# A hybrid encoder step on one core: embedding tiles, last loads, state stores and expert loads put in another order

## The chip, the core and the metric

The kernel runs on one core of a Trainium2 chip. The core has a matmul engine (TensorE, PE in the profile), a vector engine (VectorE, DVE), an activation engine (ScalarE, ACT), a general engine (GpSimd, POOL) and a queue processor (SyncE, SP) that here issues most of the transfers. ScalarE and GpSimd issue transfers too, each on a queue of its own; sixteen DMA engines serve all queues. The time is that of one launch on the device, in microseconds (us); lower is better.

## The reference

One inference step of a one-layer encoder, for a prompt of 1024 frames and eight streams of 16 new frames each (1152 rows of 1024 numbers, nine tiles of 128 rows; tile 8 holds the streams):

```python
h = rmsnorm(x); z = h @ w_in      # columns: q_a k_a v_a | q_b k_b v_b g_b | gate_a gate_b
A = band_softmax_attention(q_a, k_a, v_a, rel_bias)       # own chunk and 8 chunks of 64 before
B, state = retention(rope(q_b), rope(k_b), v_b, state)    # per-head decay, chunkwise
m = sigmoid(gate_a) * (A @ w_proj_a) + sigmoid(gate_b) * (silu(g_b) * norm(B) @ w_proj_b)
x = x + m @ w_out
x = x + hier_moe(rmsnorm(x))      # best of 4 groups, best 2 of its 8 experts, SwiGLU
x = x + (p @ w_ple_proj) * sigmoid(rmsnorm(x) @ w_ple_gate)
y = rmsnorm(x)
```

Outputs are y, the new keys and values of branch A and the retention states, for the prompt and for the streams. The streams' attention reads 256 cached keys and values each.

## The kernel before

Every large product is done in three passes (`split_product`): both factors are split into a high part that the multiplier takes exactly and a low part, and x_hi*w_hi, x_hi*w_lo and x_lo*w_hi are summed. So each weight needs a copy (high, mostly ScalarE) and a subtraction (low, DVE or GpSimd) ahead of its use. The program of each engine is written out by hand, with semaphore waits; nothing reorders it. `Counter` and `DmaCounter` are semaphores with a head start ("credit") that one engine has to give before waits for turns -1 and -2 can pass.

The stages, in order:

1. `stage_a` normalizes the nine tiles, transposed, and forms q, k and v of branch A with `project`. It stores the split tiles (`hx`) and sums of their halves (`sx`) for later.
2. `stage_c` (prompt attention), `stage_r` (retention, then its sample part) and `stage_s` (sample attention) run while the other columns of `z` are formed by `Hosted`. It does these products by a seven-product scheme on halves: forms "11", "21", "T2", "T3", "T1", "T4", "22", whose weights T1 to T4 are differences made in `mix`. Its slabs (three matmuls each) are dealt over slots (`SLOTS`); a unit is four slabs; for each slot there are `products` on TensorE, `evicts` and `splits_lo` on DVE (in `stage_c` GpSimd does `splits_lo` and `mix`), `splits_hi` on ScalarE, and `sync` (loads and stores of units) on SP. The slots of the sample part of retention are SLOT_S to SLOT_S + 7, with 4, 12, 8, 8, 4, 4, 4, 12 slabs. In `stage_c`, slots 0 to 3 have 8 slabs; the first form takes 20 slabs, so the second form ("21") begins with slab 20 in slot 2, and its four low parts come from GpSimd behind all sixteen subtractions of `mix`.
3. `stage_merge` and `stage_d` combine the branches, apply `w_out` and compute the routing logits.
4. `stage_e` turns logits into routing: `counted` (matmuls that count the tokens of each expert), `sel_ready` (selection matrices), the ids' products (18 small matmuls that place tokens in expert blocks), `ids_ready`. Between these TensorE forms the embedding `p @ w_ple_proj`, tile by tile (`embedded(t)`, 12 matmuls each); ScalarE's `evict(t)` copies it out in two halves and stores it to `emb_scratch`. GpSimd gathers the rows of expert blocks 0 and 1.
5. `stage_f` does the 32 expert blocks. `rows(e)` transposes the gathered rows, `product(0..2)` are gate, up and down. Weights of expert e + 2 are loaded when those of e have been used. ScalarE's turn 0 waits, ahead of the first SiLU (line 2850), for all embedding stores. The loads of the first two experts (`c.first_experts`: gate0, up0, down0, gate1, up1, down1, 2 MB each) are issued in `stage_d` (two) and `stage_e` (four).
6. `stage_g` is for overfull experts. `stage_h` gathers each tile's two expert rows, adds them, and applies the embedding, whose gate weights `w_ple` are loaded and split at the end of `stage_f` (`ple_hi` on ScalarE).

Around the change: in `stage_a`'s last tile SP issues the first hosted loads, q loads of the next stage and the weights "11", "12", "22", "21" between its stores. In `stage_r` SP's last acts are four state stores (`states(1, range(4))`), and its first act in `stage_s` is `s.credit(sp)`. TensorE's first act in `stage_s` is to wait for the last state rounds (`r_out`) and for cached keys, and to transpose them (`keys(0)`, line 1772).

## Time and profile before

| | us |
|---|---|
| median of 3 runs | 1908.8 |
| lowest, highest | 1905.3, 1910.64 |
| the profiled execution's own time | 1907.15 |
| its span (first to last instruction) | 1905.3 |
| TensorE busy in the span | 1810.3 (95%) |
| DVE busy | 1281.1 (67%) |
| ScalarE busy | 838.8 (44%) |
| GpSimd busy | 421.4 (22%) |
| granted TensorE clock, mean | 0.978 of full |
| read from and written to DRAM | 431.78 MB, 105.25 MB |

The profile is of one execution. Its span is 1.85 us shorter than that execution's time, the part around the first and last instruction. An engine can be busy and still not be at its peak; the clock of TensorE has two levels, 1.2 and 2.4 GHz, and the granted clock says what share of the higher one a stretch had.

### The profile page before, as it was taken

To read this page: it belongs to the slowest core of one execution; us is meant where nothing else is said; L and a number is where in the kernel's file an instruction comes from. 1 tells how busy PE (TensorE), PEld (TensorE's weight loads), DVE (VectorE), ACT (ScalarE), POOL (GpSimd) and SP (SyncE) were. 2 spreads that over 40 slices of the span, in tenths; PEclk is the share of its full clock that TensorE was granted. 3 is DMA by queue.
4 is the path that set the end of the run, shared out by engine and by line. 5 is a ranking of instruction groups with operands and counts; after the bars stand their busy time and mean duration, and the time that the engine had idled before them with its cause. 6 is when DMAs were issued, how large, how long until landed. Compare 5 with 4: busy or idle time off the path is not lost. (4 is left out here: it accounts for less than half of the span.)

```text
span 1905.3 us, 26629 instructions
## 1 busy us (share of the span) xinstructions
PE 1810.3 (95%) x9302; PEld 1476.2 (77%) x9302; DVE 1281.1 (67%) x1662; ACT 838.8 (44%) x1052; POOL 421.4 (22%) x380
## 2 busy tenths in 40 slices
PE   6999999999999999899999997899999999999698
PEld 5887777777778876678888876788888888888486
DVE  5443566666677785566446336789889889888674
ACT  4221333434310110244222114677877777777442
POOL 1121554254253261002221002100000000000320
PEclk9999999999999999899999998899999999999799
DMA  8777788755868876895236329699999999998752
GB/s 261 258 271 276 250 288 289 259 165 185 275 239 295 299 269 226 298 382 210 100 120 219 126 100 387 248 404 398 392 409 394 394 402 399 396 402 326 265 192 78
DMA packets 142706, 530.91 MB, mean 279 GB/s; under 512 B 20624, under 2 KB 32024, under 8 KB 128024
## 3 DMA queue, kind: packets, MB, share of 16 engines
q1 hardware_dynamic: 132832, 503.66, 71.7%
q0 software_dynamic: 7200, 18.88, 2.8%
q10 hardware_dynamic: 2584, 7.21, 1.1%
q8 instruction: 52, 0.85, 0.2%
q14 instruction: 38, 0.31, 0.1%
HBM read 431.78 MB, written 105.25 MB: 282 GB/s over the span
## 5 line engine op out<-in xcount | busy, mean ns | idle before, releaser
L2889 DVE TENSOR_TENSOR expert_w_rounded<-arena,expert_w_rounded 128x2048 fp32r<-128x2048 f32 x126 | 283.1, 2289 | 37.3 <-ACT expert_w_rounded L2824 35.3
L161 PE MATMUL psum<-host_w_rounded,host_x_rounded 128*128 128x512 f32 x640 | 263.2, 411 | 17.7 <-issue 5.7
L163 PE MATMUL psum<-host_w_rounded,host_x_rounded 128*128 128x512 f32 x640 | 253.2, 396 | 0.0
L162 PE MATMUL psum<-host_w_rounded,host_x_rounded 128*128 128x512 f32 x640 | 253.1, 395 | 0.0
L162 PE MATMUL psum<-expert_w_rounded,expert_x_rounded 128*128 128x512 f32 x640 | 249.9, 391 | 0.0
L2824 ACT ACTIVATE expert_w_rounded<-arena 128x2048 fp32r<-128x2048 f32 x126 | 233.9, 1911 | 0.5 <-ACT arena L2543 0.5
L161 PE MATMUL psum<-expert_w_rounded,expert_x_rounded 128*128 128x512 f32 x504 | 202.0, 401 | 0.0
L163 PE MATMUL psum<-expert_w_rounded,expert_x_rounded 128*128 128x512 f32 x504 | 197.0, 391 | 0.0
L399 ACT ACTIVATE host_w_rounded<-arena 128x512 fp32r<-128x512 f32 x140 | 78.6, 619 | 235.4 <-PE psum L163 234.9
L161 PEld LDWEIGHTS psum<-host_w_rounded,host_x_rounded 128*128 128x128 f32 x640 | 122.6, 192 | 49.3 <-issue 18.7
L163 PEld LDWEIGHTS psum<-host_w_rounded,host_x_rounded 128*128 128x128 f32 x640 | 122.3, 191 | 26.9
L162 PEld LDWEIGHTS psum<-host_w_rounded,host_x_rounded 128*128 128x128 f32 x640 | 122.8, 192 | 23.0
L162 PEld LDWEIGHTS psum<-expert_w_rounded,expert_x_rounded 128*128 128x128 f32 x640 | 120.9, 189 | 23.4
L415 POOL TENSOR_TENSOR host_w_rounded<-arena,host_w_rounded 128x512 fp32r<-128x512 f32 x68 | 88.7, 1327 | 170.1 <-ACT host_w_rounded L399 170.1
L2824 ACT ACTIVATE first_gate_rounded<-arena 128x2048 fp32r<-128x2048 f32 x64 | 119.1, 1918 | 1.2 <-DMA arena<-w_down_e 1.2
L380 POOL TENSOR_TENSOR arena<-arena 128x512 f32<-128x512 f32 x80 | 106.1, 1358 | 38.5 <-DMA arena<-w_in 34.7
L2807 POOL COPY arena<-arena 128x1 int32 x30 | 13.3, 442 | 453.0 <-PE psum L2942 453.0
L161 PE MATMUL psum<-first_gate_rounded,expert_x_rounded 128*128 128x512 f32 x264 | 104.5, 396 | 7.5 <-DVE expert_x_rounded L2895 7.5
L163 PEld LDWEIGHTS psum<-expert_w_rounded,expert_x_rounded 128*128 128x128 f32 x504 | 94.6, 188 | 20.5
L161 PEld LDWEIGHTS psum<-expert_w_rounded,expert_x_rounded 128*128 128x128 f32 x504 | 95.2, 189 | 17.7
L163 PE MATMUL psum<-first_gate_rounded,expert_x_rounded 128*128 128x512 f32 x264 | 104.3, 395 | 0.0
L1117 ACT ACTIVATE arena<-psum 128x640 f32<-128x640 f32 (+4 forms) x64 | 36.6, 572 | 136.1 <-PE psum L1169 136.1
(311 smaller groups left out, 3795.4 us busy)
## 6 DMA issues: line engine op xcount, KB each, us to landing
arena<-w_gate_e SPq DMA_DIRECT2D x32, 2048.0 KB, 14.2
arena<-w_up_e SPq DMA_DIRECT2D x32, 2048.0 KB, 14.6
arena<-w_down_e SPq DMA_DIRECT2D x32, 2048.0 KB, 13.3
host_x_rounded<-hx_scratch SPq DMA_DIRECT2D x80, 512.0 KB, 5.0
host_x_rounded<-sx_scratch SPq DMA_DIRECT2D x80, 512.0 KB, 4.7
arena<-w_in SPq DMA_DIRECT2D x25, 1024.0 KB, 8.8
y_scratch<-arena SPq DMA_DIRECT2D x49, 512.0 KB, 12.0
z_scratch<-arena SPq DMA_DIRECT2D x90, 256.0 KB, 5.6
```

The costliest lines, as they stand in the source:

```text
L161: nc.tensor.matmul(out, x_hi, w_hi, start=first, stop=False)
L162: nc.tensor.matmul(out, x_hi, w_lo, start=False, stop=False)
L163: return nc.tensor.matmul(out, x_lo, w_hi, start=False, stop=last)
L380: op(raw[b[out]][:, k], raw[b[one]][:, k], raw[b[other]][:, k], ALU.subtract).then_inc(self.mixed, 1)
L399: self.c.nc.scalar.activation(self.high_x[q % 2][:, piece], self.raw[self.buffer[g][name]][:, piece], ACT.Copy).then_inc(self.hi_ready, 1)
L415: (op or self.c.nc.vector.tensor_tensor)(self.raw_x[out][:, piece], self.raw[n][:, piece], self.high_f[q % 2][:, piece], ALU.subtract).the ...
L1117: nc.scalar.activation(pT[:, h % 2, 0:nb, :].rearrange("p k n -> p (k n)"), pT_cols[:, 0:nb * P], ACT.Copy).then_inc(*pT_out.inc)
L2807: nc.gpsimd.tensor_copy(c.idx[:, b:b + 1], c.block_ids[:, ds(e, 1)]).then_inc(*idx_ready.inc)
L2824: nc.scalar.activation(c.exact(his[0 if last_down(n, e) else n][:, half, :]), halves[b][n][:, half, :], ACT.Copy).then_inc(*w_hi_ready[n].inc)
L2889: nc.vector.tensor_tensor(c.exact(raw), raw, c.high(his[0 if last_down(n, e) else n][:, half, :]), ALU.subtract).then_inc(*w_lo_ready[n].inc)
```

## The change

Six edits, all of order; no arithmetic is added or removed.

- First stage, last tile, SP: the q loads of the next stage go ahead of two of the four hosted activation loads, and the weight loads "22" and "21" behind the last stores.
- Retention to sample attention: the last hosted slot (SLOT_S + 7, 12 slabs) is done by TensorE after `keys(0)`, not before; DVE's evictions and low parts of slots SLOT_S + 6 and + 7 move into `stage_s`, around the copies of q; GpSimd gives the credit that SP gave; ScalarE waits for the store of `state_p` ahead of `keys(1)`.
- Routing: embedding tiles are dealt 0, 1 | counting | 2 to 6 | ids' products | 7, and tile 8 comes behind `rows(0, 0)` of the first expert. ScalarE evicts tile 7 behind the split of the first up weights and tile 8 behind the split of the first rows. TensorE's wait for tile 8's eviction moves behind the first gate product.
- Loads up1 and down1 are issued in `stage_f`, once the gather of block 1 has landed, not in `stage_e`.
- End of the experts, ScalarE: one of the four splits of `w_ple` goes between the two halves of the last eviction and three behind it; before, two went ahead of it and two behind.
- The first two loads of embedding tiles move into `stage_h`, behind the second gather of tile 0.

```diff
--- before.py
+++ after.py
@@ -781,23 +781,24 @@
                 sp.wait_ge(*hx_stored(PT - 2, 0))
                 sp.wait_ge(*proj_done(t, 1))
                 H.load_raw(sp, 0, "11")
-                for u in range(4):
-                    H.load(sp, u)
+                H.load(sp, 0)
+                H.load(sp, 1)
                 A.sums_stored(sp)
                 A.load_q(sp, 0)
                 A.load_q(sp, 1)
+                H.load(sp, 2)
+                H.load(sp, 3)
                 sp.wait_ge(*proj_done(t, 2))
                 H.load_raw(sp, 0, "12")
             sp.wait_ge(*k_out(t))
             sp.dma_start(row(c.o["k_all"], t), k).then_inc(*k_stored.inc(b))
-            if t == NT - 1:
-                sp.wait_ge(*proj_done(t, 3))
-                H.load_raw(sp, 0, "22")
-                H.load_raw(sp, 0, "21")
             sp.wait_ge(*v_out(t))
             sp.dma_start(row(c.o["v_all"], t), c.vA[:, t] if t < PT else c.vS).then_inc(*v_stored.inc(b))
             sp.wait_ge(*qT_out(t))
             sp.dma_start(row(c.qT, t), qT.rearrange("p f n -> p (f n)")).then_inc(*qT_stored.inc(b))
+        sp.wait_ge(*proj_done(NT - 1, 3))
+        H.load_raw(sp, 0, "22")
+        H.load_raw(sp, 0, "21")
 
     @block.scalar
     def _(act):
@@ -1479,8 +1480,6 @@
                     one = st[2 * j + par][:, h, :]
                     nc.vector.scalar_tensor_tensor(one, one, c.decay_sample[h], ps[:, banks[j], (h % 2) * DV:(h % 2 + 1) * DV],
                                                    ALU.mult, ALU.add).then_inc(round_out, 1)
-        hosted(SLOT_S + 6)
-        hosted(SLOT_S + 7)
 
     @block.scalar
     def _(act):
@@ -1581,7 +1580,6 @@
                                            start=True, stop=True)
             ins.then_inc(round_done, 1)
             H.products(pe, SLOT_S + 3 + r)
-        H.products(pe, SLOT_S + 7)
 
 
 def stage_s(c, block):
@@ -1615,8 +1613,6 @@
 
     @block.sync
     def _(sp):
-        s.credit(sp)
-
         def load_keys(n):
             sp.wait_ge(*kT_done(n - 2))
             R.load_keys(sp, n)
@@ -1657,12 +1653,15 @@
 
     @block.gpsimd
     def _(pool):
+        s.credit(pool)
         pool.wait_ge(r_out, r_all)
         nc.gpsimd.memset(cv[:, :, 2, :], 0.0).then_inc(values_padded, 1)
         F.ungated(pool)
 
     @block.vector
     def _(dve):
+        H.evicts(dve, SLOT_S + 6)
+        H.splits_lo(dve, SLOT_S + 6)
         dve.wait_ge(q_in, 16)
         dve.wait_ge(c.even_stored, 16 * DEC_B // 2)
         nc.vector.memset(qs, 0.0).then_inc(weights_padded, 1)
@@ -1672,6 +1671,8 @@
             rows = slice(64 * half, 64 * half + 64)
             dst = qs[rows].rearrange("p b (f two) x -> p f two b x", two=2)[:, :, half]
             nc.vector.tensor_copy(dst, qT[rows].rearrange("p f (b x) -> p f b x", b=DEC_B)).then_inc(qs_ready, 1)
+        H.evicts(dve, SLOT_S + 7)
+        H.splits_lo(dve, SLOT_S + 7)
         dve.wait_ge(c.bias_e_in, 16 * HA)
 
         def taken(n):
@@ -1736,6 +1737,7 @@
         keys(0)
         weights(0)
         H.splits_hi(act, slots(0)[0])
+        act.wait_ge(c.state_stored, 16)
         keys(1)
         weights(1)
         act.wait_ge(weights_padded, 2)
@@ -1812,6 +1814,7 @@
 
         pe.wait_ge(r_out, r_all)
         keys(0)
+        H.products(pe, SLOT_S + 7)
         pe.wait_ge(qs_ready, 2)
         scores(0)
         H.products(pe, slots(0)[0])
@@ -2524,7 +2527,7 @@
     @block.sync
     def _(sp):
         s.credit(sp)
-        for dst, src, sem in c.first_experts[2:]:
+        for dst, src, sem in c.first_experts[2:4]:
             sp.dma_start(dst, src.rearrange("(p k) n -> p k n", p=P)).then_inc(sem, 16)
 
     @block.scalar
@@ -2550,7 +2553,8 @@
             p_high(t)
         act.wait_ge(*exp_in(0))
         nc.scalar.activation(gexp, g4, ACT.Exp).then_inc(*gap_exp.inc)
-        for t in range(NT):
+        c.evict_embedding = evict
+        for t in range(NT - 2):
             if t == 2:
                 act.wait_ge(*gap_ready(0))
                 nc.scalar.activation(gap, gap, ACT.Exp).then_inc(*gap_exp.inc)
@@ -2596,15 +2600,15 @@
         rows = both.rearrange("p t e -> p (t e)")
         nc.tensor.matmul(ps[:, 0, 0:NT * NE], T["before"], rows, start=True, stop=True)
         nc.tensor.matmul(ps[:, 1, 0:NE * NT], T["ones"], both.rearrange("p t e -> p e t"), start=True, stop=True).then_inc(*counted.inc)
-        for t in range(2, NT - 3):
+        for t in range(2, NT - 2):
             embedded(t)
         for n in range(TOP * NT):
             if n % NT == 0:
                 pe.wait_ge(*sel_ready(0, n // NT + 1))
             last = nc.tensor.matmul(ps[:, 2, 0:IDS], c.exact(at_slot[:, n, :]), c.exact(at_block[:, n, :]), start=n == 0, stop=n == TOP * NT - 1)
         last.then_inc(*ids_done.inc)
-        for t in range(NT - 3, NT):
-            embedded(t)
+        embedded(NT - 2)
+        c.embed = embedded
 
     @block.vector
     def _(dve):
@@ -2794,10 +2798,11 @@
                     L.stage.credit(sp)
                     sp.wait_ge(*up_done(e))
                     L.load_x(sp, 0)
+        sp.wait_ge(*g_in(1, 1))
+        for dst, src, sem in c.first_experts[4:]:
+            sp.dma_start(dst, src.rearrange("(p k) n -> p k n", p=P)).then_inc(sem, 16)
         turns(sp, turn, last=4)
         L.load_x(sp, 1)
-        for t in range(2):
-            L.load_emb(sp, t)
 
     @block.gpsimd
     def _(pool):
@@ -2854,11 +2859,6 @@
                 w_hi(2, e, b, 0)
                 w_hi(2, e, b, 1)
                 hidden_hi(e, last_hhT_hi)
-            if not new:
-                act.wait_ge(c.ple_in, 16 * (KD + 1))
-                act.wait_ge(*gate_done(NE - 1))
-                ple_hi(0)
-                ple_hi(1)
             if ahead:
                 w_hi(0, e + 1, 1 - b, 0)
                 w_hi(0, e + 1, 1 - b, 1)
@@ -2870,14 +2870,20 @@
                     act.wait_ge(*down_done(e - 1, h + 1))
                     act.wait_ge(*y_stored(e - 3, 1 - b))
                     nc.scalar.activation(y[:, 1 - b, h * BANK:(h + 1) * BANK], ps[:, 5 + h, :], ACT.Copy).then_inc(*y_out.inc)
+                    if not new and h == 0:
+                        act.wait_ge(c.ple_in, 16 * (KD + 1))
+                        act.wait_ge(*gate_done(NE - 1))
+                        ple_hi(0)
             if not new:
-                ple_hi(2)
-                ple_hi(3)
+                for n in range(1, 4):
+                    ple_hi(n)
 
         act.wait_ge(c.over_ready, 1)
         w_hi(1, 0, 0, 0)
         w_hi(1, 0, 0, 1)
+        c.evict_embedding(NT - 2)
         rows_hi(0)
+        c.evict_embedding(NT - 1)
         turns(act, turn)
 
     @block.vector
@@ -2968,6 +2974,8 @@
                 pe.wait_ge(*hg_lo_ready(e))
                 pe.wait_ge(*silu_out(e - 1))
                 product(0, e, b, ps[:, 0, :], hg, hg_hi, slice(0, DE), gate_done, his_by_slab[0])
+                if isinstance(e, int) and e == 0:
+                    pe.wait_ge(*c.embedded(NT - 1))
             if old and new:
                 hidden(e - 1)
             if new:
@@ -2984,8 +2992,8 @@
                 for h in range(2):
                     down(e - 1, 1 - b, h, last_hhT, last_hhT_hi, last_down_hi)
         pe.wait_ge(c.ids_ready, 1)
-        pe.wait_ge(*c.embedded(NT - 1))
         rows(0, 0)
+        c.embed(NT - 1)
         turns(pe, turn)
 
 
@@ -3126,6 +3134,9 @@
             sp.dma_start(row(c.o["y_all"], t), out[:, t % 2]).then_inc(*out_stored.inc(t % 2))
 
         s.credit(sp)
+        sp.wait_ge(*y2_in(0, 0))
+        for t in range(2):
+            L.load_emb(sp, t)
         for t in range(2, 5):
             load_x(t)
         for t in range(NT + 2):
```

## Rows read from the trace of the kernel before

**Rows 1.** The page: busy us, share of the span, instructions.
```profile
PE 1810.3 (95%) x9302; PEld 1476.2 (77%) x9302; DVE 1281.1 (67%) x1662; ACT 838.8 (44%) x1052; POOL 421.4 (22%) x380
```

**Rows 2.** TensorE's waits: line and releaser, us in total, times, longest.
```profile
PE psum L3308 <- DVE arena L3184: 14.7, 1, 14.7
```

**Rows 3.** Timeline, first stage to attention: start, us, engine, line, operation, [idle before].
```profile
177.54 0.94 SPq L342 DMA_DIRECT2D arena<-w_in  x2
...
183.60 15.21 POOL L380 TENSOR_TENSOR arena<-arena 128x512 f32<-128x512 f32 x12 [34.73 <-DMA arena<-w_in]
...
190.98 0.29 DVE L1078 SCALAR_TENSOR_TENSOR arena<-psum,arena 128x128 f32<-128x128 f32 x1 [9.14 <-DMA qT_scratch<-arena]
...
193.82 0.34 PE L1169 MATMUL psum<-arena 128*128 128x128 f32 x1 [3.97 <-DVE arena L1090]
...
203.96 7.50 POOL L415 TENSOR_TENSOR host_w_rounded<-arena,host_w_rounded 128x512 fp32r<-128x512 f32 x6
...
209.09 0.39 PE L161 MATMUL psum<-host_w_rounded,host_x_rounded 128*128 128x512 f32 x1
...
209.77 0.39 PE L161 MATMUL psum<-host_w_rounded,host_x_rounded 128*128 128x512 f32 x1
```

**Rows 4.** Timeline, retention to sample attention, SP and TensorE.
```profile
769.48 0.38 SPq L1230 DMA_DIRECT2D arena<-cache_k_a  x1
...
777.36 4.02 SPq L1300 DMA_DIRECT2D state_s<-arena  x4
...
782.48 1.94 PE L1772 MATMUL psum<-arena 128*128 128x128 f32 x8 [5.52 <-SPq L62]
...
786.44 6.45 SPq L1230 DMA_DIRECT2D arena<-cache_k_a  x2
...
787.71 0.63 PE L161 MATMUL psum<-host_w_rounded,host_x_rounded 128*128 128x512 f32 x1
...
788.99 0.63 PE L161 MATMUL psum<-host_w_rounded,host_x_rounded 128*128 128x512 f32 x1
...
794.26 1.04 PE L1772 MATMUL psum<-arena 128*128 128x128 f32 x8
```

**Rows 5.** Landing of the key load (line 1230) issued at 786.44.
```profile
DMA to landing us min/median/max: 5.9/5.9/5.9
```

**Rows 6.** Stretch 778 to 790: busy us by engine, clock, DMA share, GB/s.
```profile
778.00:790.00 12.00, 6.79 (x33) 5.29 (x34) 4.32 (x10) 2.33 (x5) 0.00 (x0) 0.63 1.00 321
```

**Rows 7.** Timeline, routing and first expert, three engines.
```profile
1172.08 3.15 PE L2604 MATMUL psum<-e_select_rounded 128*128 128x50 f32 x18 [2.52 <-DVE e_select_rounded L2667]
...
1176.76 1.22 POOL L2575 DMA_INDIRECT arena<-xn_scratch,arena  x1 [5.95 <-DVE arena L2680]
...
1193.18 0.79 PE L161 MATMUL psum<-first_gate_rounded,expert_x_rounded 128*128 128x512 f32 x1 [4.82 <-DVE expert_x_rounded L2895]
...
1201.00 0.60 ACT L2850 ACTIVATE arena<-psum 128x512 f32<-128x512 f32 x1 [7.41 <-PE psum L163]
...
1209.98 0.49 PE L161 MATMUL psum<-first_gate_rounded,expert_x_rounded 128*128 128x512 f32 x1 [2.69 <-DVE expert_x_rounded L2895]
```

**Rows 8.** Landing of the embedding stores (line 2545) issued at 1155.6 and 1158.4.
```profile
DMA to landing us min/median/max: 10.3/10.3/10.3
...
DMA to landing us min/median/max: 14.7/14.7/14.7
```

**Rows 9.** DMA queues, 1150 to 1175 (q1 SP, q10 ScalarE): packets, MB, share.
```profile
q1 hardware_dynamic: 639, 9.21, 87.0%
q10 hardware_dynamic: 373, 1.40, 13.7%
```

**Rows 10.** The chain that ended last, experts to last stage: start, us, what.
```profile
1769.50 0.59 ACT arena L2872
1770.17 3.01 DMA y_scratch<-arena
...
1775.34 6.13 DMA arena<-y_scratch,arena
```

## The prediction

> **What bounds the kernel now.** I read the page's busy times first, then TensorE's waits, then the order of time around each edit. TensorE is busy 95% of the span, 1810.3 of 1905.3 us [rows 1], so 95 us of pauses are all that a change of order can win, plus what the lower clock costs behind them. The costliest wait is 14.7 us ahead of the last stage's transposes [rows 2]. In the order of time stand 3.97 us [rows 3], 5.52 us [rows 4] and 2.52, 4.82 and 2.69 us [rows 7], all in places that the change touches. A pause has a tail. In [rows 4] a slab of three products takes 1.28 us after one (787.71 to 788.99, the 1.2 GHz level); in [rows 3] it takes 0.68 us (209.09 to 209.77, the 2.4 GHz level). So the prize looks like some 15 us of waits and their tails. The question at each place is what comes next once the wait is gone.
>
> **A, first stage to attention.** The change issues the last store of q ahead of the two 1 MB weight loads, and the q loads ahead of two of the four activation loads. DVE now starts attention at 190.98, when that store has landed [rows 3]. Both loads are issued at 177.54 and stand in front of it; moved behind, their 2 MB free it some 5 us earlier (the engines move about 0.4 MB per us when full), so DVE can start near 185, and TensorE's 3.97 us wait at 193.82 should go. What is late next is POOL. It starts its mixes when the "12" weights land, at 183.60, needs 15.21 + 5 us for sixteen of them, and only from 203.96 makes the low parts of the second form, six in 7.50 us, 1.25 each [rows 3]. The fourth is ready at 209.0, and TensorE began the slab that needs it at 209.77. The issue time of the "12" load, and the bytes ahead of it, do not change. Hence TensorE, however early, can gain 0.8 us at most here. ScalarE's split of "21" waits for a load that now lands about 1.3 us later; that makes the stretch before the POOL gate longer, but has 5 us of room. If the "22" load came more than a microsecond late, POOL's second mix (due near 188.7) would slip and I would lose up to 1 us. I take +0.5 (bounds -1 to +0.8). Nothing else is issued: the moved splits and loads are the same instructions.
>
> **B, retention to sample attention.** TensorE waits 5.52 us for a credit that SP gives only after its four state stores [rows 4]. The change lets POOL, idle there, give it; the transposes of the first keys then go ahead of the last 12 hosted slabs, and two evictions and their low parts on DVE move with them. Moving them past DVE's wait for the even state stores costs nothing, as SP passed that same wait by 769.48 [rows 4], before the first moved eviction is due; queued behind it are the memsets, the copies of q and then those evictions. ScalarE's new wait (state_p stored) has the second keys' copies behind it; that store is issued ahead of all eight hosted slots of this part, so it is covered; uncovered, it would add its landing, some 6 us. TensorE is then through both scores and the first softmax's transposes near 785 at full clock. Next in its order are keys 2. Their load stands in SP's queue behind the hosted loads of the last slot, which now end one key step later (1.04 us), behind four state stores (4.02 us from 777.36) and behind two value loads. Now it is issued at 786.44 and takes 5.9 us to land [rows 4, 5], at 792.3; TensorE used it at 794.26. SP loses its own 3 us of waiting, but the DMA engines were 1.00 busy from 778 to 790 [rows 6], so an earlier issue only lengthens the line: the landing goes by bytes and moves to 792 to 793.4. TensorE gains 1 to 2 us on 794.26, having idled some 8 us, and then runs keys 2 (1.94 instead of 1.04 us) and about three slabs (1.28 instead of 0.68) at 1.2 GHz: 2.1 to 2.5 us lost. I take -1.2, with bounds -2.3 (latest landing, longest tail) and +4 (the loads land 3.6 us after issue, as if the engines were free, and the wait is short).
>
> **C, routing to the first expert.** Moving embedding tile 6 ahead of the ids' products fills the 2.52 us wait before them [rows 7]; nine of the eighteen then run at full clock too, which brings the ids and the gather (1176.76) 0.7 us forward. Expert loads up1 and down1 leave this stretch, so the gather lands in about the 6.1 us of a gather in the last stage [rows 10], at 1182. TensorE idles near 5 us ahead of it, transposes at 1.2 GHz (1.9 us), and does tile 8 in the shadow of ScalarE's and DVE's splits of the rows (3.8 to 5.1 us). The first gate product starts at 1188.4 to 1189.2, not 1193.18 [rows 7], already at full clock, and ends 7 us earlier. That is the visible gain. What is late next is the activation of that product (1201.00 [rows 7]): ScalarE waits in front of it for all nine embedding stores. Tile 8 is now evicted last, at 1188.4 plus 1.1 (two copies of the shape that takes 0.59 in [rows 10]), so its store is issued near 1189.6. SP's new wait for the second gather releases up1 and down1, 4 MB, from about 1183.5, and the next gate load follows at 1194; behind that wait stand all of SP's expert loads, but none is needed before it lands. So the store runs against full queues. The first embedding store did so alone and took 10.3 us; the next, queued behind it, 14.7 [rows 8]. I take 10.3: the store lands at 1199.9, the activation runs at 1200.0. From there the chain of two weight splits on ScalarE and two on DVE, the hidden product and the rows is 8.98 us long (1201.00 to 1209.98), and TensorE waits for it as before, only longer. C gives +1.0; with the tile ending at the early end, +1.8. I take +1.3, bounds -4 (the store takes 15 us) and +7 (a store as quick as in quiet). In the stretch where stores and loads overlapped, ScalarE's queue moved 1.40 MB in 373 packets beside 9.21 MB in 639 on SP's [rows 9]. The Trainium skill (DMA: Bandwidth & Descriptors, "Queues, rings and completion order") says that each DMA engine takes turns between queues, a packet at a time. By equal turns of packets of 3.75 and 14.4 KB the store would get a fifth of the engines, and as an estimate land in 8.3 us; the rows' own division, 1.40 of 10.6 MB, is less, and the measured 10.3 us stands.
>
> **D, experts to the last stage.** ScalarE now does one of the four splits of the gate weights between the last two evictions instead of two ahead of both. The second ran at 1769.50 for 0.59 us and the store left at 1770.17 [rows 10], though TensorE's last product had ended at 1768.3; it can now run at 1768.4 and the store leave near 1769.15: 1.0 us. It lands in 3.01, and the gathers behind it took 6.13 with two embedding loads (1 MB) ahead of them; those now wait for the second gather. I give that 0.5 us. The third and fourth splits end about 1 us later; DVE's low parts end near 1777.8, ahead of the gathers. Behind the new wait stand the embedding loads, used 20 us later, and the x loads, which wait for the same rows anyway. D is +1.5 (0.8 to 2.0).
>
> **Sum.** 0.5 - 1.2 + 1.3 + 1.5 = 2.1 us. The profiled execution took 1907.15 us, 1.85 more than its span; by its own time it would become 1905.0. The median shown is 1908.8, so I predict 1906.7.
>
> **Rivals.** (1) Forecast, chance 0.50: each removed wait is followed at once by a later gate. (2) The last embedding store lands within 4 us, like one in a quiet stretch, and C keeps 7 us: 2.1 + 5.7 gives 1901.0. For it: the visible 7 us; against it: [rows 8, 9]. Chance 0.15. (3) The keys' load is not bound by bytes and B keeps 4 us: 2.1 + 5.2 gives 1901.5. For it, only that the engines moved 321 GB/s there, not 400 [rows 6]. Chance 0.11. (4) Queues take turns by packets and the store takes 8.3 us: C gains 2 us more, 1904.7; chance 0.12. The Trainium skill's page named above is the rule behind this one. (5) Slower: the store behind up1, down1 and the next gate load takes as long as the queued one, 14.7 us. Landing at 1204.3 it puts the activation 3.3 us later than now, 4.6 us from my C, and the sum becomes -2.5: 1911.3. It decides from a landing time of 12.4 us, where the sum is zero. Chance 0.12, of which about half with B or A at its bad end too.
>
> **How the numbers follow.** About 0.3%, 5.7 us, is what a measurement of this kernel can tell from no change. Rivals 2 and 3 pass it (0.26, and a little from mixtures); of rival 5 a third. So faster 0.27, same 0.67, slower 0.06. The range 1900.0 to 1911.5 reaches over rivals 2, 3 and 4 and just takes in 5; the likeliest case alone is 1903.5 to 1909.
>
> **What would show it.** In the changed trace: DVE's first attention row near 185 but POOL's low parts still from 204, with TensorE waiting for POOL near 205 (A); the first keys' transposes near 769, then a wait of 6 to 8 us for the cached keys with a granted clock of half behind it (B); the first gate product near 1189 less the shift, its activation waiting for an embedding store, and TensorE idle 7 to 8 us ahead of the second gate product (C); the last y store 1 us after the last product (D). It is wrong if that store lands quickly, if keys 2 are there at 787, or if POOL's mixes start well before 183.

## The result, and the profile after

Over 20 executions of each, before took 1905.85 us (median) and the changed kernel 1910.73 us: ratio 1.0023, interval 1.0015 to 1.0031. It is slower by 0.23%, 4.4 to 4.9 us; the forecast was 2.1 us faster. (The forecast of 1906.7 us started from a median of 1908.8 over three runs of before, 3 us above the median over 20; so the measured 1910.73 us is compared here by its difference from before.) The profiled execution of after has a span of 1913.3 us, 8.0 more than the one of before. That pair exaggerates: executions of one kernel lie up to 10 us apart, and the experiments below say which part of the 8 us belongs to the change.

The page of the profile after, busy us (answers [rows 1]), and TensorE's waits (line and releaser, us in total, times, longest; the first answers [rows 2]):

```profile
PE 1806.7 (94%) x9302; PEld 1472.6 (77%) x9302; DVE 1281.1 (67%) x1662; ACT 838.2 (44%) x1052; POOL 421.4 (22%) x380
```

```profile
PE psum L3319 <- DVE arena L3195: 13.6, 1, 13.6
PE psum L161 <- DVE expert_x_rounded L2901: 11.4, 1, 11.4
...
PE psum L1774 <- DMA arena<-cache_k_a: 8.5, 1, 8.5
...
PE psum L161 <- ACT arena L3274: 3.0, 1, 3.0
PE psum L2948 <- issue: 3.0, 1, 3.0
```

The old waits for a credit [rows 4] and for the ids' selection [rows 7] are gone, and three longer ones stand at or near the same places: 8.5 us for the second cached keys, 11.4 us for the second gate product (before 2.69 there), 3.05 us in the last stage where before had 1.79.

**A.** Timeline of after, first stage to attention (answers [rows 3]):

```profile
181.05 1.45 SPq L342 DMA_DIRECT2D arena<-w_in  x2
...
185.09 15.23 POOL L380 TENSOR_TENSOR arena<-arena 128x512 f32<-128x512 f32 x12 [34.40 <-DMA arena<-w_in]
...
187.19 0.29 DVE L1079 SCALAR_TENSOR_TENSOR arena<-psum,arena 128x128 f32<-128x128 f32 x1 [3.53 <-DMA qT_scratch<-arena]
...
190.21 0.33 PE L1170 MATMUL psum<-arena 128*128 128x128 f32 x1 [2.28 <-DVE arena L1091]
...
193.75 0.45 PE L1170 MATMUL psum<-arena 128*128 128x128 f32 x1 [2.61 <-ACT arena L1118]
...
205.44 7.48 POOL L415 TENSOR_TENSOR host_w_rounded<-arena,host_w_rounded 128x512 fp32r<-128x512 f32 x6
```

DVE starts 3.8 us earlier (5.6 if the 1.8 us by which this execution was late before the edit are taken off). POOL still starts when the "12" weights land and makes the low parts of the second form from 205.4, and TensorE waits for it four times there, 1.4 us together. TensorE's old wait of 3.97 us [rows 3] has not gone: 2.28 us for DVE and 2.61 us for ScalarE stand in its place.

**B.** Timeline of after, retention to sample attention, TensorE and SP (answers [rows 4]), and the landing of the key loads issued at 790.60 (answers [rows 5]):

```profile
772.86 1.09 PE L1774 MATMUL psum<-arena 128*128 128x128 f32 x8
...
782.55 4.05 SPq L1301 DMA_DIRECT2D state_s<-arena  x4
...
786.78 1.18 SPq L1627 DMA_DIRECT2D arena<-cache_v_a  x1
...
790.60 0.95 SPq L1231 DMA_DIRECT2D arena<-cache_k_a  x2
...
797.13 1.97 PE L1774 MATMUL psum<-arena 128*128 128x128 f32 x8 [8.53 <-DMA arena<-cache_k_a]
...
800.17 0.63 PE L161 MATMUL psum<-host_w_rounded,host_x_rounded 128*128 128x512 f32 x1
801.45 0.63 PE L161 MATMUL psum<-host_w_rounded,host_x_rounded 128*128 128x512 f32 x1
```

```profile
DMA to landing us min/median/max: 6.5/6.9/7.3
```

TensorE transposes the first keys 9.6 us earlier than in before, waits 8.53 us for the load of the second ones, and the slabs behind them run at the 1.2 GHz level (1.28 us each).

**C.** Timeline of after, ScalarE and SP around the first gate product, and the landing of the last embedding store (issued at 1194.34):

```profile
1190.65 0.33 SPq L2803 DMA_DIRECT2D arena<-w_up_e  x1
...
1193.03 0.39 PE L161 MATMUL psum<-first_gate_rounded,expert_x_rounded 128*128 128x512 f32 x1
...
1194.34 0.33 ACTq L2548 DMA_DIRECT2D emb_scratch<-arena  x1
...
1206.08 1.28 ACT L2855 ACT_TABLE_LOAD   x1 [11.77 <-DMA emb_scratch<-arena]
1207.37 0.60 ACT L2855 ACTIVATE arena<-psum 128x512 f32<-128x512 f32 x1
...
1216.32 0.79 PE L161 MATMUL psum<-first_gate_rounded,expert_x_rounded 128*128 128x512 f32 x1 [11.37 <-DVE expert_x_rounded L2901]
```

```profile
DMA to landing us min/median/max: 11.6/11.6/11.6
```

The store lands 11.6 us after its issue, and then comes something the prediction did not have: a load of ScalarE's function table, 1.28 us, ahead of the activation. In the trace of before the same load lay under the first gate product and ended 7.4 us ahead of the activation at 1201.00 [rows 7]:

```profile
1192.31 1.28 ACT L2850 ACT_TABLE_LOAD   x1
```

**D.** Chain of after (answers [rows 10]), then the timeline: the embedding loads, the first gather of the third tile on GpSimd, DVE's addition for that tile, and the wait of TensorE it ends in:

```profile
1775.76 2.90 DMA y_scratch<-arena
...
1780.94 6.07 DMA arena<-y_scratch,arena
```

```profile
1787.02 0.81 SPq L2708 DMA_DIRECT2D arena<-emb_scratch  x2
...
1788.66 0.94 POOL L3159 DMA_INDIRECT arena<-y_scratch,arena  x1 [2.10 <-DVE arena L3195]
...
1797.23 1.29 DVE L3188 SCALAR_TENSOR_TENSOR arena<-arena 128x1024 f32<-128x1024 f32 x1 [2.12 <-DMA arena<-y_scratch,arena]
...
1810.38 0.77 PE L161 MATMUL psum<-ple_w_rounded,ple_x_rounded 128*128 128x512 f32 x1 [3.05 <-ACT arena L3274]
```

### The profile page after: what moved, and what is told of

Same layout as the page of the kernel before. It is cut to its first block and busy times, and to the rows that moved or that the text cites. A ratio compares the mean times of both kernels' runs of the same rounds, so it can differ in the third digit from the quotient of the medians.

```text
span 1913.3 us, 26628 instructions
## 1 busy us (share of the span) xinstructions
PE 1806.7 (94%) x9302; PEld 1472.6 (77%) x9302; DVE 1281.1 (67%) x1662; ACT 838.2 (44%) x1052; POOL 421.4 (22%) x380
## 5 line engine op out<-in xcount | busy, mean ns | idle before, releaser
L161 PE MATMUL psum<-first_gate_rounded,expert_x_rounded 128*128 128x512 f32 x264 | 103.6, 392 | 11.4 <-DVE expert_x_rounded L2901 11.4
```

Of the source, the lines that this page charges most:

```text
L161: nc.tensor.matmul(out, x_hi, w_hi, start=first, stop=False)
```

## How the parts were measured

Executions of an unchanged stretch differ by a microsecond or more (up to 4.3 us in the longest one), so one pair of traces cannot price an edit of 1 us. All kernels run the same 2164 slabs (three products each, one for each pass of the split product), so I compare the start of the n-th slab in each trace with its start in the trace of before, and read how this offset changes over a stretch. A kernel that lacks an edit is a control for its stretch. The stretches by the clock of before: A from 50 to 268 us, B from 727 to 837, C from 837 to 1214, D from 1767 to 1896. Each entry is worked out from the two traces (us; + is slower than the trace of before); parts that a kernel has are in bold.

| kernel | A | B | C | D | offset at end |
|---|---|---|---|---|---|
| after | **-0.4** | **+2.1** | **+0.3** | **+1.4** | +8.0 |
| only_a | **-0.8** | +0.2 | +2.5 | -0.3 | +4.8 |
| only_b | -0.6 | **+1.5** | -0.3 | -0.8 | +3.4 |
| only_c | -0.2 | -0.1 | **+0.8** | -1.5 | +0.7 |
| only_d | -0.6 | +0.1 | -0.2 | **+1.9** | +3.8 |
| b_keys | -0.5 | **-4.6** | -0.5 | -0.7 | -1.6 |
| c_behind | -0.6 | -1.4 | **-7.9** | -0.7 | -8.6 |
| c_early | -0.4 | -0.5 | **-4.2** | -1.1 | -4.7 |
| d_split | -0.3 | -1.7 | -1.0 | **-1.5** | -2.3 |
| best | 0.0 | **-5.7** | **-6.4** | **-1.7** | -14.2 |
| best_table | -0.1 | **-6.0** | **-7.4** | **-1.4** | -13.7 |
| after_behind | **-0.3** | **+1.9** | **-6.6** | **+3.6** | 0.0 |
| after_emb | **-0.1** | **+0.3** | **+0.3** | **-0.8** | +4.1 |

Controls, the trace of before counted as one of them with 0.0, average -0.3 in A, -0.5 in B (-1.7 to +0.2), +0.1 in C (-1.0 to +2.5) and -0.7 in D (-1.5 to 0.0). Against them, the mean of the kernels that have an edit as it was made: A -0.1, B +1.9, C +0.4, D +3.0 us. Their sum is 5.2 us, beside the 4.4 to 4.9 of the times. These are means of a few single executions: the three kernels with all of D's edit spread from +1.4 to +3.6 there. Of the 8.0 us of the profiled pair itself only 3.3 lie in the four stretches. Another 1.7 arose ahead of 50 us and 2.6 between 268 and 727 us, which no edit touches; there the kernels scatter from 0.0 to +1.8 and from -1.2 to +3.1.

## Experiments

Times are medians over 11 or 12 executions (5 for `c_behind`, 6 for `best` and `best_table`), each beside runs of before on the same chip (1905.0 to 1905.2 us). The 95% interval of a ratio is given in brackets; one thousandth is 1.9 us.

**Each part alone.** The hunks of the diff shown above, one group at a time, the rest as before: `only_a` (first stage), `only_b` (retention and sample attention), `only_c` (embedding deal, up1 and down1), `only_d` (ple_hi and the embedding loads).

> The kernel before with the first-stage edit alone (q loads ahead of two activation loads, the weight loads 22 and 21 behind the last stores). Local theory, from the offsets between the traces of before and after: TensorE leaves the first-stage edit about 0.7 us later than before (offset +0.7 at the last slab of the first form, +1.45 at 269 us), because TensorE arrives early and then waits for GpSimd's low parts and for DVE; the 1.8 us longer wait near 525 us is variation of one execution and is not seen here. Time 0.7 us above before. Rival (the prediction): 0.5 us faster. Rival (A is the cause of the late wait): the wait near 525 us for a load of the stored sums is 4.3 us here too, not 2.5, and the time is 2.5 us above before.

Measured: 1906.0 us, ratio 1.0003 (0.9992 to 1.0014). Stretch A is no slower than in the controls. The local theory's 0.7 us was the scatter of one pair. The rival with the wait near 525 us falls too: the wait is 3.4 us in `only_a` and 4.2 in `only_b`, which lacks A, and the offset grows there by 0.6 us in the one and by 2.3 in the other. A is worth nothing that can be measured, inside the bounds of its term.

> The kernel before with the edits between retention and sample attention alone. The prediction and the local theory agree: 1.1 to 1.2 us slower than before, with a wait of about 8 us for the second cached keys. Rival (the keys come earlier when the rest of the change is not there, or the low clock ends sooner): no difference or up to 4 us faster. Rival (B is the whole loss): 4 to 5 us slower.

Measured: 1906.4 us, ratio 1.0005 (0.9996 to 1.0014), an 8.5 us wait for the second keys, stretch B 2.0 us above the controls' mean. The time alone does not tell it from before; with the traces the prediction's term stands.

> The kernel before with the routing edits alone (embedding tiles dealt anew, up1 and down1 issued behind the second gather). Local theory: 0.5 us faster (offset +6.9 ahead of the routing, +6.4 behind the second gate product), the last embedding store landing near 11.6 us after issue. Prediction: 1.3 us faster. Rival (the store is the loss): landing over 12.4 us and slower than before by 1 us or more.

Measured: 1907.4 us, ratio 1.0007 (0.9994 to 1.0020). The store lands after 11.4 us, and the table load follows it; the source view of the activation's line in this kernel:

```profile
L2854 ACT ACT_TABLE_LOAD  x1: 1283/1283/1283, 1201.4 to 1201.4; - x1
L2854 ACT ACTIVATE arena<-psum x1: 597/597/597, 1202.7 to 1202.7; 128x512 f32<-128x512 f32 x1
```

The first gate product started at 1188.53, as forecast, but the activation at 1202.7 and not 1200.0. What the product gained is gone: no gain by any measure, where 1.3 us was forecast. The store did not take the 12.4 us that the slower rival asked for; with the table load behind it, 11.4 us did the same.

> The kernel before with the two edits at the end of the experts alone (one split of the embedding gate weights between the evictions, the first two embedding loads behind the second gather). Local theory: the first transposes come 0.9 us earlier, but the second tile's gathers then meet the embedding loads, and the last stage gives back 2.2 us: 1.3 us slower than before. Prediction: 1.5 us faster. Rival (the give-back in the trace of after was variation): 0.9 us faster.

Measured: 1908.5 us, ratio 1.0012 (1.0003 to 1.0021): slower alone. The offset jumps by 2.4 us between slabs 2035 and 2040 (between 2.4 and 4.2 us in all three kernels with the moved loads, under 0.1 in every other). Landing of the first gather of the third tile, in before and then in `only_d` (the second takes 5.5 and 8.9):

```profile
DMA to landing us min/median/max: 5.4/5.4/5.4
```

```profile
DMA to landing us min/median/max: 8.4/8.4/8.4
```

**Second keys ahead.** `b_keys` is `only_b` with this:

```diff
+        sp.wait_ge(*R.keys_in(0, 0))
+        R.load_keys(sp, 2)
         states(1, range(4))
...
         load_values(1)
-        load_keys(2)
```

> The retention edits alone, and the load of the second cached keys issued ahead of the four state stores instead of behind them and the value loads. Theory (only the landing of these keys holds TensorE, as the prediction said): it is issued near 779, lands near 785, TensorE's 8.5 us wait is gone with its low clock, and from slab 780 to slab 836 it gains some 4 us on before, where the edits alone lost 0.8. Rival (another gate is right behind, the values or the softmax chain on DVE): a wait of several us stays near 790 and the gain is under 1.5 us. Rival (bytes): the keys push the hosted loads back, and TensorE waits for these instead.

Measured: 1902.6 us, ratio 0.9984 (0.9970 to 0.9998); stretch B is 4.1 us below the controls and 6 us below `only_b` (by the times, 4 us). The second keys are transposed without a wait, with the next gate 7.5 us later. TensorE and SP of this kernel:

```profile
782.62 0.43 SPq L1230 DMA_DIRECT2D arena<-cache_k_a  x1
...
783.10 3.48 SPq L1300 DMA_DIRECT2D state_s<-arena  x4
...
788.50 1.04 PE L1774 MATMUL psum<-arena 128*128 128x128 f32 x8
...
795.97 0.87 PE L1806 MATMUL psum<-arena 128*32 128x128 f32 x24 [3.70 <-DMA arena<-v_all]
```

The load is issued at 782.62 and lands 5.3 us later, with the state stores behind it, and no wait for hosted loads appears. So the load's place in SP's queue, not the engines' bytes, set the keys' time. What holds TensorE next are the values, 3.70 us at 795.97.

**Where up1 and down1 go.** `c_behind` is `only_c` with the first edit, `c_early` with the second:

```diff
-        sp.wait_ge(*g_in(1, 1))
+        for n, stored in enumerate(c.emb_stored):
+            sp.wait_ge(stored, 48 if n == 0 else 32)
         for dst, src, sem in c.first_experts[4:]:
```

```diff
-        for dst, src, sem in c.first_experts[2:4]:
+        for dst, src, sem in c.first_experts[2:]:
...
-        sp.wait_ge(*g_in(1, 1))
-        for dst, src, sem in c.first_experts[4:]:
-            sp.dma_start(dst, src.rearrange("(p k) n -> p k n", p=P)).then_inc(sem, 16)
```

> The routing edits alone, but up1 and down1 issued once all embedding stores have landed, not once the second gather has. Theory (the last embedding store was slow because up1 and down1, 4 MB, went ahead of it): it lands 3 to 4 us after issue, the activation of the first gate product runs when that product ends, near 1196 and not 1202.7, with its table load in the product's shadow, and TensorE starts the second gate product 4 to 6 us earlier than with the routing edits alone; time 4 to 5 us below them. Rival (the store is slow by itself, by its form, as it was at 1155): it still takes over 10 us and nothing changes. Rival (up1 and down1 come late): a new wait of ScalarE for the second up weights takes the gain.

> The routing edits alone, with up1 and down1 issued in the routing stage as before. If up1 and down1 alone made the last store late, it lands in 3 to 4 us here too and the second gate product starts 4 to 6 us earlier than with the routing edits alone, unless the early embedding stores (10 to 15 us behind those loads) now hold the seven tiles or the gathers: then the ids' products start later by 2 to 3 us and take half of it back. Rival (the wait is for something else): as the routing edits alone.

Measured: `c_behind` 1896.7 us, ratio 0.9958 (0.9944 to 0.9973); `c_early` 1904.4 us, ratio 0.9994 (0.9985 to 1.0004). ScalarE and SP of `c_behind`, and the landing of the last store:

```profile
1187.48 0.33 ACTq L2545 DMA_DIRECT2D emb_scratch<-arena  x1
1191.71 1.28 ACT L2855 ACT_TABLE_LOAD   x1 [4.27 <-DMA emb_scratch<-arena]
1193.01 0.60 ACT L2855 ACTIVATE arena<-psum 128x512 f32<-128x512 f32 x1
```

```profile
1191.60 0.33 SPq L2801 DMA_DIRECT2D arena<-w_up_e  x1
```

```profile
DMA to landing us min/median/max: 4.1/4.1/4.1
```

The two loads are issued 5.5 us later than in `only_c` (there at 1186.08, and the third 2 MB load at 1194.18, both ahead of the landing), and the store takes 4.1 us instead of 11.4; stretch C is 8 us below the controls, and the time 8.5 us below before. In `c_early` the last store is quick too (4.2 us), but TensorE waits 6.6 us ahead of the first rows instead of 3.0. Between 1174 and 1186 its gathers land after 8.6 us, where those of `c_behind` take 4.3, and its embedding stores after 8.3 instead of 2.8, with up1 and down1 in flight; so moving those loads was right and their new place wrong. TensorE's waits in `c_early`:

```profile
PE psum L2945 <- issue: 6.6, 1, 6.6
```

**The split alone.** `d_split` has the moved `ple_hi`, and the embedding loads where they were.

> The one split of the embedding gate weights between the last two evictions alone; the embedding loads stay where they were before. Theory (the loads behind the gather cost the 2.5 us that the last stage loses, between its slabs 2035 and 2040): this jump is absent, and the time is 0 to 0.7 us below before. Rival (the later splits cost it, their low parts being late for the first gate product of the last stage): the jump is there, 2 us slower than before.

Measured: 1904.9 us, ratio 1.0001 (0.9991 to 1.0010), no jump. The gathers of the third tile land after 7.0 us, between before and `only_d`: some of their lateness comes without the moved loads, and TensorE does not feel it. TensorE of this kernel and of `only_d` ahead of the second tile's products (time, duration, [idle before]):

```profile
1801.52 0.47 PE L161 MATMUL psum<-ple_w_rounded,ple_x_rounded 128*128 128x512 f32 x1 [1.76 <-ACT arena L3262]
1802.30 0.40 PE L161 MATMUL psum<-ple_w_rounded,ple_x_rounded 128*128 128x512 f32 x1
```

```profile
1806.06 0.47 PE L161 MATMUL psum<-ple_w_rounded,ple_x_rounded 128*128 128x512 f32 x1 [2.62 <-ACT arena L3263]
1807.04 0.63 PE L161 MATMUL psum<-ple_w_rounded,ple_x_rounded 128*128 128x512 f32 x1
1808.32 0.63 PE L161 MATMUL psum<-ple_w_rounded,ple_x_rounded 128*128 128x512 f32 x1
```

A pause of 1.76 us leaves the slabs at 0.7 us (granted clock 1.00 from 1800 to 1808); one of 2.62 is followed by slabs of 1.28 (1807.04 to 1808.32; granted clock 0.82 from 1804 to 1808, 0.75 from 1808 to 1812). 0.9 us of lateness at the pause became 2.4. (The second tile's products wait for rows of later tiles by the order of the programs: TensorE waits for ScalarE's first gate activation, which ScalarE does behind the square of the fourth tile, whose sum DVE forms behind the third tile's.)

**Repairs together, and in the whole change.** `best` has the edits of B, C and `ple_hi`, not A and not the moved embedding loads, with the repairs of `b_keys` and `c_behind`, and issues the four state stores behind the first two value loads. `best_table` adds one activation:

```diff
+        c.silu_table = lambda: nc.scalar.activation(c.tiny, emb[(NT - 2) % 4][:, 0:8], ACT.Silu)
...
         rows_hi(0)
+        c.silu_table()
         c.evict_embedding(NT - 1)
```

`after_behind` is the whole change with the edit of `c_behind`; `after_emb` the whole change with the two embedding loads back at the end of the expert stage.

> The retention edits with the second cached keys ahead, and now also the first two value loads ahead of the four state stores; the routing edits with up1 and down1 behind the embedding stores; the one split between the last evictions; nothing of the first-stage edit and the embedding loads where they were. Theory: the gains add, 5.0 us (keys ahead) and about 8 us (routing), and the 3.7 us wait for the values goes, worth 2 to 4 more with its low clock: 12 to 15 us below before, near 1892. Rival (the engines are full from 778 to 790, so what goes ahead only pushes the rest back): 10 us below, with a new wait for a hosted load near 795.

> As the run beside it, and ScalarE applies one Silu to eight columns (into an unused tile) ahead of the last embedding eviction, so that its function table (1.28 us) is loaded before the wait for the embedding stores and not behind it. Theory (this load stood between the landing of the store and the first activation, which the prediction forgot): the activation runs 1.2 us earlier after the store lands, and the second gate product starts 1.2 us earlier. Rival: the load displaces the last eviction and its store by as much, and nothing is gained.

> The whole change, with up1 and down1 issued behind the embedding stores. Theory: what this repair gave to the routing edits alone (9.8 us from slab 836 on in the traces, 8 to 10 by the times) it gives here: 1901 to 1903, 3 to 4 us below before. Rival (the parts disturb each other): under 5 us gained on the whole change.

> The whole change, with the first two embedding loads left at the end of the expert stage. Theory: the jump of 2.7 us between slabs 2035 and 2040 is gone; 1908, 2.5 us below the whole change. Rival (the loads only fill time that TensorE waits anyway): no difference.

Measured: `best` 1893.3 us, ratio 0.9936 (0.9916 to 0.9956), 11.8 us below before: the gains of the repairs add. The 2 to 4 us more that were expected from the values are not seen: stretch B gives 1.1 us more than in `b_keys`, 1.4 in `best_table`, which is within the scatter of the controls. The values no longer hold TensorE; in their place stands a shorter wait, 2.55 us at 794.61, for later keys. `best_table` 1892.7 us, ratio 0.9933 (0.9914 to 0.9952), not to be told from `best` by time. ScalarE of `best_table`:

```profile
1179.70 1.28 ACT L2559 ACT_TABLE_LOAD   x1
1180.99 0.21 ACT L2559 ACTIVATE tiny<-arena 128x8 f32<-128x8 f32 x1
...
1183.39 0.33 ACTq L2550 DMA_DIRECT2D emb_scratch<-arena  x1
1188.28 0.60 ACT L2861 ACTIVATE arena<-psum 128x512 f32<-128x512 f32 x1 [4.92 <-DMA emb_scratch<-arena]
```

The activation now follows the landing at once (in `best` 1.29 us behind it), TensorE's wait ahead of the second gate product falls from 4.15 to 3.21 us. Stretch C is 1.0 us shorter, which alone would show nothing: the four kernels with this place of up1 and down1 spread from -6.4 to -7.9. The Trainium skill ("ScalarE: Activation LUTs", "What ACT_TABLE_LOAD costs") gives about 1283 ns for the load, which the trace has to the nanosecond, and about 1380 ns more for a drain. Here the traces differ from the page: behind the idle wait in `best` no drain is seen, and 1.29 us separate the start of the load, at the landing, from the activation.

`after_behind` 1903.7 us, ratio 0.9988 (0.9976 to 1.0000): 7 us below the whole change, by this one wait; more than the 5 us below which the rival would have held, and not quite the 1901 to 1903 us that were expected. `after_emb` 1908.5 us, ratio 1.0013 (0.9999 to 1.0027): about 2 us below it, as expected, with no jump; the two intervals overlap, so here the missing jump in the trace is the stronger sign.

## Why the prediction was wrong, point by point

- **Bound and places**: right but for the last stage. The two largest new waits stand where the prediction put them, at keys 2 (8.5 us, 6 to 8 said) and at the activation behind the embedding store (11.4 us ahead of the second gate product, 7 to 8 said). The third, 3.05 us in the last stage, it did not have.
- **A** (+0.5, bounds -1 to +0.8): mechanism right in the main, POOL is the gate: in `only_a` TensorE has gained 3.3 us ahead of the slabs that wait for POOL (slab 234) and has lost 2.4 of them again behind those (slab 242). The 3.97 us wait did not go as said, 2.3 and 2.6 us are left. Measured over the stretch 0.1 us gained against the controls, which is nothing.
- **B** (-1.2, bounds -2.3 to +4): right. Keys 2 landed at 797.1; less the 4.2 us by which that execution was late ahead of this edit, that is 792.9, where 792 to 793.4 was said. Cost 1.9 us against the controls, inside the bounds. The reason given was in part wrong: it said an earlier issue only lengthens the line, and `b_keys` shows that an earlier place gives 6 us by the traces, 4 by the times.
- **C** (+1.3): the gate is right, two terms of the sum are wrong. The step "the store lands at 1199.9, the activation runs at 1200.0" took 10.3 us for the landing, and it was 11.4 to 11.6; and it left out the table load, 1.28 us, which before hid under the gate product and now cannot start until the store has landed. Together 2.4 to 2.6 us, which turns +1.3 into -1.1 to -1.3; the controls say -0.4, and their scatter is 1.2 us. Rival 5's turning point, a landing of 12.4 us, was not reached; with the table load counted it is 11.1, and was passed.
- **Rival 4** (equal turns by packets, 8.3 us) and rival 2 (4 us) are excluded as things stood, though 4.1 us came at once when the loads stood behind. By the Trainium skill's rule of equal turns (DMA: Bandwidth & Descriptors, "Queues, rings and completion order") the store would have had more of the engines, by the prediction's estimate a fifth, than it got: in `only_c` between 1186 and 1202 its queue had 13% of the engines' time and the loads' 80%. These runs do not show why. Nor is the 8.3 us wholly accounted for: 0.5 MB at a fifth of 0.42 MB per us takes 6.0 us, and no row stands for the rest.
- **D** (+1.5, bounds 0.8 to 2.0): this is the step that failed; with its error of 4.5 us alone the forecast's +2.1 would have been -2.4. The visible half was right: the last y store leaves 1.0 us earlier than the trace's offset would have it. The gather behind it took 6.07 us, not half a microsecond less than 6.13; the two embedding loads, in before issued 2 to 3 us ahead of the first gather while the y store landed, had cost it nothing that shows. The other half, "Behind the new wait stand the embedding loads, used 20 us later", asked only when the moved loads are needed, not what they then stand in front of. They are now issued 1.6 us ahead of the third tile's gathers, with the next x load right behind them. Those gathers take 3 to 4 us longer to land than in before, and 1.4 to 2.3 longer than in `d_split`. DVE's two additions wait for them, ScalarE's squares and its gate activation follow (with a table load of 1.28 us between, as in before), and TensorE's next products wait 2.6 us or more and then run at the 1.2 GHz level. The moved loads cost about 3.6 us by the traces (D +3.0 with them, -0.6 without), 2 to 4 us by the times (`only_d` against `d_split`, the whole change against `after_emb`), where a gain of 0.5 was booked.
- **Sum**: +0.1 - 1.9 - 0.4 - 3.0 = -5.2 us for the forecast's +2.1. Of the 7.3 us between them D holds 4.5, C 1.7, B 0.7 and A 0.4.
- **Chances**: rival 5 was the only one on the right side, and C alone was not enough for it. No rival had D slower, and D's bounds excluded it. The measured 4.4 to 4.9 us are under the 5.7 us that the text called no change; 20 executions of each told them apart.

Left open: why the store took 11.4 us against loads of 4 MB and more, and whether the two value loads ahead of the state stores gave anything in `best`.

## What to carry to other kernels

When a transfer is moved later, look at what is issued behind its new place before asking when its own data are used: two loads that were harmless while a store landed cost 2 to 4 us ahead of later gathers, and 4 MB of loads released one step later gave back 7 us. Behind every wait that is made longer, list all the instructions it now holds, a function-table load included, which before may have been hidden for free. And a repair can be a line or two: the change without its first-stage edit and with the embedding loads left alone, the keys' load and the state stores put elsewhere and up1 and down1 released later, is 0.6% faster than before, not 0.2% slower.

## What the runs showed of the hardware that was not expected

- A 0.5 MB store issued 3.4 us behind the second of two 2 MB loads on another queue, and 4.3 us ahead of a third, landed after 11.4 us (`only_c`); the same store took 4.1 us when those loads waited for it (`c_behind`).
- Behind an idle wait for a DMA, ScalarE's table load added 1.3 us and no more (`best`, `c_behind`: 1.28 us for the load, the activation 1.3 us behind its start).
- In the last stage a pause of TensorE of 1.8 us (before, `d_split`) left the granted clock at its higher level, one of 2.6 us (`only_d`) was followed by slabs at the lower, though the slabs ahead of both ran at the higher; the two cases differ by 0.8 us at the pause and by another 1.6 us behind it.
- Single executions of stretches that no edit touches differ by up to 4.3 us (between 268 and 727 us), so a comparison of two traces gave 8.0 us where 4.4 to 4.9 were real.
